# Weighing all but four expert rows of a tile on TensorE in a decoder layer with PEER retrieval

### What does this kernel compute?

```python
def peer_chunk(xc, w_query, sub_keys, peer_u, peer_v):
    ...
    g = jax.nn.softmax(top_s, axis=-1)
    u = peer_u[idx]
    a = jax.nn.gelu(jnp.einsum('cd,chkd->chk', xc, u).astype(jnp.float32), approximate=False)
    v = peer_v[idx]
    return jnp.einsum('chk,chkd->cd', (g * a).astype(v.dtype), v).astype(xc.dtype)
```

### What was edited?

The choice of where a pick is summed no longer follows the estimated loads of the two engines. The first four picks of tiles 0 to 7 are summed on VectorE, and all others on TensorE. Of the 366 accumulations on VectorE 32 stay; no other line is edited.

```diff
@@ -408,14 +408,7 @@
             dve_load += sum(cost(*x)[1] for x in SLOTS[g][k])
         dve_load += 1.35
         k = n - START[t]
-        if t == NT:
-            pick = False
-        elif k < 4:
-            pick = True
-        elif k == 4:
-            pick = False
-        else:
-            pick = dve_load + 1.35 < pe_load + 2.0
+        pick = t != NT and k < 4
         if pick:
             dve_load += 1.35
         else:
```

### What did one profiled run look like?

One profiled execution on the slowest core, in us unless ns is written; L12 is line 12 of the kernel. 1 busy time (PEld: TensorE's weight loads), 2 busy tenths in 40 slices (PEclk: granted clock), 3 DMA queues, 4 the chain that ended last, 5 costly groups with the idle time before them and its releaser, 6 DMA issues.

```text
span 4195.9 us, 31632 instructions
## 1 busy us (share of the span) xinstructions
PE 3028.0 (72%) x8753; PEld 1516.4 (36%) x8753; DVE 2622.0 (62%) x5584; ACT 754.2 (18%) x1757; POOL 2418.5 (58%) x2196
## 2 busy tenths in 40 slices
PE   4565754777988687897677767887557678767677
PEld 2452443443333233343223333444443343222221
DVE  1136543696777556899866565665566778755554
ACT  1011211112314111111122231211111111111111
POOL 0003433346546445444677577777567777777776
PEclk9687887898989889898898888887778999988999
DMA  4757787789989998887899999999999999999999
GB/s 120 102 167 274 234 213 244 280 281 352 335 268 321 273 254 316 312 293 234 305 386 399 358 393 390 381 394 333 325 369 405 402 404 380 407 400 409 409 410 361
DMA packets 520021, 1352.66 MB, mean 322 GB/s; under 512 B 59360, under 2 KB 197320, under 8 KB 519837
## 3 DMA queue, kind: packets, MB, share of 16 engines
q0 software_dynamic: 313344, 1140.99, 71.9%
q1 hardware_dynamic: 206503, 209.66, 18.8%
HBM read 1328.02 MB, written 22.48 MB: 322 GB/s over the span
## 4 chain that ended last, share of the span: by engine, by line
PE 27%; DMA 26%; POOL 17%; DVE 15%; issue 7%; SPq 5%; ACT 1%; DVEq 0%; ACTq 0%
DMA vbuf<-in_peer_v_dram,idx_all 9%; POOL vbuf L702 9%; POOL ubuf L689 8%; PE pY L1277 7%; DMA RW<-in_w_branch_attn_dram 7%; PE pb L1202 4%; DVE ubuf L1888 3%; PE pb L978 3%; SPq L871 3%; PE pb L1224 3%; DMA RW<-c_scratch 3%; PE pb L1209 2%; DMA RW<-in_w_out_dram 2%; DMA RW<-in_cache_k_dram 2%; PE pb L1067 2%
## 5 line engine op out<-in xcount | busy, mean ns | idle before, releaser
L689 POOL DMA_INDIRECT ubuf<-in_peer_u_dram,idx_all x1088 | 1213.4, 1115 | 1192.9 <-DVE dots L1888 575.7
L1277 PE MATMUL pY<-vbuf,dg 128*128 128x512 f32 (+1 forms) x2888 | 1516.0, 663 | 501.6 <-DMA vbuf<-in_peer_v_dram,idx_all 356.4
L1888 DVE CUSTOM_DVE_ANT_0 ubuf<-ubuf,hnf 128x1024 f32<-128x1024 f32 x1088 | 1322.8, 1221 | 588.7 <-DMA ubuf<-in_peer_u_dram,idx_all 581.2
L702 POOL DMA_INDIRECT vbuf<-in_peer_v_dram,idx_all x1088 | 1202.2, 1105 | 565.0 <-issue 285.1
L1277 PEld LDWEIGHTS pY<-vbuf,dg 128*128 128x128 f32 (+1 forms) x2888 | 549.1, 203 | 1323.3 <-issue 696.0
L1908 DVE SCALAR_TENSOR_TENSOR acc<-vbuf,wgt,acc 128x1024 f32<-128x1024 f32 x366 | 470.2, 1285 | 59.2 <-DMA vbuf<-in_peer_v_dram,idx_all 53.8
L1202 PE MATMUL pb<-R,RW 128*128 128x128 f32 (+3 forms) x1024 | 289.4, 451 | 268.1 <-DMA RW<-in_w_branch_attn_dram 268.1
L1490 ACT ACTIVATE gel<-dots 128x4 f32<-128x4 f32 x272 | 55.9, 205 | 1707.2 <-DVE dots L1888 1706.4
L1202 PEld LDWEIGHTS pb<-R,RW 128*128 128x128 f32 x1024 | 204.1, 230 | 358.9 <-DMA RW<-in_w_branch_attn_dram 280.7
L1498 ACT ACTIVATE dg<-ident,wgt 128x128 f32<-128x128 f32 (+1 forms) x722 | 255.9, 386 | 433.1 <-DVE wgt L1896 432.6
L1251 PE MATMUL pb<-R,RW 128*128 128x128 f32 (+3 forms) x1024 | 255.2, 403 | 19.3 <-DMA RW<-in_w_query_dram 17.4
(11 more groups left out here) (220 smaller groups left out, 2256.5 us busy)
## 6 DMA issues: line engine op xcount, KB each, us to landing
RW<-in_w_in_dram SPq DMA_DIRECT2D x16, 2048.0 KB, 21.1
RW<-in_w_in_dram SPq DMA_DIRECT2D x64, 512.0 KB, 15.7
RW<-in_w_query_dram SPq DMA_DIRECT2D x32, 1024.0 KB, 8.9
ubuf<-in_peer_u_dram,idx_all POOLq DMA_INDIRECT x1088, 10.3
vbuf<-in_peer_v_dram,idx_all POOLq DMA_INDIRECT x1088, 10.3
RW<-in_w_out_dram SPq DMA_DIRECT2D x8, 2048.0 KB, 14.5
R<-in_x_prompt_dram SPq DMA_DIRECT2D x16, 512.0 KB, 8.2
RW<-in_w_branch_pool_dram SPq DMA_DIRECT2D x32, 256.0 KB, 14.7
```

What stands on the lines that cost most here:

```text
L689: pool.indirect_dma_start(out=ubuf[:, n % RING, :], out_offset=None, in_=peer_u[0], in_offset=bass.IndirectOffsetOnAxis(ap=idx_all[:, t, k ...
L702: pool.indirect_dma_start(out=vbuf[:, m % RING, :], out_offset=None, in_=peer_v[0], in_offset=bass.IndirectOffsetOnAxis(ap=idx_all[:, t, k ...
L1277: ins = pe.matmul(pY[0:rows, half, :], dg[:, CPE[m] % RING, 0:rows], vbuf[:, m % RING, half * 512:(half + 1) * 512], start=first, stop=(CP ...
L1888: dve.tensor_tensor_reduce(ubuf[:, n % RING, :], ubuf[:, n % RING, :], hnf[:, par, :], 1.0, 0.0, ALU.mult, ALU.add, dots[:, q % 2, n % GRP ...
```

### What were the times without the change?

| | before |
|---|---|
| median of 3 runs | 4202.5 us (4195.97 to 4208.98) |
| the profiled execution's own time | 4197.72 us |
| its span in the trace | 4195.9 us |
| TensorE matmul, busy | 3028.0 us (72%) |
| TensorE weight load, busy | 1516.4 us (36%) |
| VectorE, busy | 2622.0 us (62%) |
| GpSimd, busy | 2418.5 us (58%) |
| ScalarE, busy | 754.2 us (18%) |
| mean granted TensorE clock | 0.866 |

### What happened to the run time?

Run time went up by 3.6%.

| | before | after |
|---|---|---|
| median | 4198.52 us (4184.47 to 4208.98, 10 runs) | 4353.13 us (4334.55 to 4362.54, 9 runs) |
| the profiled execution's own time | 4197.72 us | 4351.28 us |
| TensorE matmul, busy | 3028.0 us | 3487.8 us |
| VectorE, busy | 2622.0 us | 2217.9 us |
| mean granted TensorE clock | 0.866 | 0.918 |

The ratio is 1.0363, 95% interval 1.0344 to 1.0382: 3.6% slower, 154.6 us between the medians.

What follows compares the result with a forecast made beforehand. It took the bound to differ by stretch: mostly TensorE in the chain of waits between 1000 and 2000 us, nearly saturated DMA engines after. Losses of 60 + 15 + 5 = 80 us gave 4280 us, between 4205 and 4365.

Steps and rivals of the forecast that it cites:

- The stage that loses: Between 1000 and 2000 us, where the chain of waits runs mostly over TensorE: 60 of the 80 us lost.
- The price of a moved pick: TensorE's time for each pick moved to it: 0.86 to 0.99 us, some 120 us for 134 picks between 1000 and 2000 us.
- The share that lands: Between 1000 and 2000 us TensorE is on roughly half of the chain, so 60 of some 120 us lengthen the path.
- VectorE's relief: Accumulations taken off VectorE: about 172 us between 1000 and 2000 us, mostly off the path; after 2000 us it buys little.
- The way to the other side: Dot products and gathers freed from accumulations ahead, TensorE's gaps filled, 46 us of VectorE waits regained: 4165 us; faster given 0.15.
- The late value buffers: After 2000 us, 95 accumulations queue behind a layer's matmuls on TensorE and buffers come free later: an estimated 15 us lost.
- Tile 0: The stretch before 1000 us: 5 us added to the loss.
- the tail: The end of the kernel: TensorE has room there, and no loss was counted.

### Why was the prediction right in direction and half the size?

The change made the kernel 3.6% slower (154.6 us, ratio 1.0363, 1.0344 to 1.0382) because TensorE, whose work ends the waits while tiles 1 and 2 run beside the widest layer group, got 132 more picks there at 1.72 us each. That stage grew from 1094.2 to 1218.5 us, +124.3 us. Two runs show it. With the same matmuls merely added to TensorE, VectorE's accumulations and the gathers left as they were, the kernel took 4364.04 us (1.0379, 1.0342 to 1.0415). With half of each moved pick's matmuls taken out of the changed kernel it took 4214.12 us (1.0027, 1.0006 to 1.0049).

- **The stage that loses.** The prediction put most of the loss between 1000 and 2000 us. Right: with the picks moved in tiles 1 and 2 alone the kernel took 4307.08 us (1.0244, 1.0212 to 1.0277).
- **The price of a moved pick, the step that failed.** The prediction took 0.86 to 0.99 us a pick, reading four matmul records of the chain as two picks. They are one. The page before has 2888 such records for 722 picks on TensorE (1088 less 366), four each: a float32 matmul over 512 columns leaves two records, 0.43 us apart. So a pick costs 4 x 0.43 = 1.72 us, and 134 picks some 230 us where the prediction had 120. The condition that the change removes had charged TensorE 2.0 us and VectorE 1.35 us for a pick, near the 1.72 and 1.29 that the traces show. The Trainium skill, page "FP8 and Floating Point Precision", section "TensorE Precision Notes", says that true FP32 takes four passes through the array; this trace shows two records, and 0.86 us for both of them together at a granted clock of 1.00. That agrees with an estimate from that page, four passes of 512 columns at the 2.4 GHz level, if a pass takes a column a cycle (4 x 512 / 2.4 = 853 ns); the passes themselves are not seen in the trace.
- **The share that lands.** The prediction put half of the added time on the path. In the stage that came out so: 531 added records x 0.43 = 228 us, of which 124 (54%) lengthened the stage. Of the rest, 75 us filled TensorE's idle time (218 to 143 us; the wait for the branch weights alone went from 40.0 to 5.4 us). The remaining 29 us go with a higher granted clock, 0.89 before and 0.94 after, at which the layer's own gate matmuls went from 637 to 603 ns a record; how much of it is the clock was not isolated. Half right times half the price is why 60 us became 124.
- **The share is no constant, and the half was luck.** One matmul a pick in place of two is close to the load that the prediction charged: two records, 0.86 us. With it the stage grew by 37 us for 269 added records (116 us, 32%), where the prediction had 60, and the kernel by 11 us, where it had 80; VectorE's relief, 7 us in this stage, is in these figures. The second half added 87 us for 262 more records (113 us, 77%). TensorE's idle time in the stage shows why: 218 us before, 153 with half of the load, 143 with all of it. The first half went largely into gaps, and the second found few left.
- **VectorE's relief.** The prediction called it mostly off the path. With the accumulations narrowed to 8 columns the kernel took 4172.59 us (0.9926, 0.9901 to 0.9951), so the relief by itself is worth 31 us of the 356 us of VectorE's time that it frees (334 x (1.286 - 0.221) us). The narrowed ones still wait for their value rows, 45.2 us against 53.8 before, so the full relief can be worth somewhat more. The way to the other side that the prediction named, 4165 us, rested on this relief and on gaps that TensorE would fill: the relief came near that size (37 us were needed), and TensorE's cost is five times as much. The two parts do not add up exactly: +159 for the added matmuls and -31 for the relief make +128, and the change measured +152 by its ratio. The intervals of the three leave the missing 24 us uncertain by some 20. Whether they are relief that a slower TensorE makes worthless, or the later release of value buffers, was not separated.
- **The late value buffers.** The prediction counted 15 us for them after 2000 us, and the stage of tiles 3 to 6 lost 20.5 us. The size came near, but the traces do not bear out the buffers, one trace of each kernel: with the matmuls merely added, which hold no buffer, that stage lost 36.8 us, and with half of the matmuls left out and every buffer freed by the same engine as after the change it lost 5.4 us. So the loss goes with TensorE's work there too. GpSimd's wait for TensorE says little, since in tiles 1 and 2 it was 382.3 us after the change, 280.8 us with half of the matmuls left out, which lost almost nothing, and 61.1 us with the matmuls merely added, which lost as much as the change. The 126 picks moved there, 217 us of TensorE, cost a tenth of that, in a stretch where the DMA share was 1.0.
- **Tile 0 and the tail.** The prediction counted 5 us for tile 0, and its stage grew by 10.8 us. In the tail it gave TensorE room, rightly: the stage of tiles 7 and 8 took 517.0 us before and 517.2 us after, with 21 picks moved.

### What carries over to other kernels?

Price a matmul by counting its records against the number of calls, and by the start of one to the start of the next: here a float32 matmul of 512 columns has two records, and the 622 ns shown for one of them overlap the next. Moving work to an engine that ends the waits in one stage costs most of its price once its gaps are full (77% of the second half of the load here, 32% of the first), while the engine that gives it up returns only what was on the path: judge each stage by its own row. A long wait for an engine at a buffer is not a price by itself: add the engine's work without the buffer, or keep the buffer and halve the work, and see which one moves the time.

### What did the runs show of the hardware?

Matmuls overlap in the records: those of a pick show a median of 592 ns (the mean is 622) while four of them start to start take 1.71 us, 0.43 each. The Trainium skill, page "Perfetto Trace Analysis", section "Identifying the Most-Contended Engine", says that matmul busy time is not a good measure of how close a kernel comes to the roofline, because pipelined instructions look smaller in the trace. That it misleads holds here too, but the other way: in tiles 1 and 2 after the change the 992 records of the picks are busy for 487.3 us, against 992 x 0.43 = 427 us start to start, so they look larger.

The granted clock in the stage of tiles 1 and 2 rose with TensorE's load: 0.89 before and with VectorE alone relieved, 0.92 with half of the added matmuls, 0.94 with all. The added matmuls of zeros, which change no result, are as costly as the real ones: with 532 records of them this stage took 1210.6 us, and with the 531 that the change adds, VectorE relieved besides, 1218.5 us.
